# A decoder layer on one core: 512-column projection matmuls, other operand roles in the plain heads, a split last scatter and earlier bias tables

## What was changed

- Projections and output projection: the high and low activations lie side by side in one tile, and one matmul of 512 columns takes both for the high weights. Its two halves lie in two halves of a PSUM bank, which VectorE adds. VectorE now takes all projection blocks out of PSUM; ScalarE took q and v before.
- Plain heads: VectorE scales the probabilities by the reciprocal of their sum, v is the stationary operand, and the head's output comes out transposed.
- The last four experts: the first three are scattered while the last one's weights come; the last one's output is left in four row groups, and each group is scattered by products of 32 rows. The last load is split in two.
- Start: bias tables are loaded over ScalarE's queue and made first; ScalarE copies and stores the rows; they are spread in two parts (first six heads, then the rest). Sums of squares of x come from a second copy of x (`x_tok`, 2 MB) by ScalarE, not from GpSimd and TensorE.
- The experts' sigmoid is one ScalarE instruction; it was an exponential there and an addition and a reciprocal on VectorE.

```diff
-LOADS_LAST = LOADS_END
+LOADS_LAST = LOADS_END[:-1] + [(FILLS_IT - 2, 1), (FILLS_IT - 1, 1)]
 ...
+            def both_sums(b, w, moving, start, stop):
+                return mm(bank[b][:, :].rearrange("p (i t) -> p i t", i=2), w, moving, start=start, stop=stop,
+                          skip_group_check=True)
 ...
-                    mm(o, hi[:, k, :], uhi[:, k, :], start=k == 0, stop=False)
-                    mm(o, hi[:, k, :], ulo[:, k, :], start=False, stop=False)
-                    last = mm(o, lo[:, k, :], uhi[:, k, :], start=False, stop=k == KT - 1)
+                    both_sums(b, hi[:, k, :], u2[:, :, k, :], k == 0, k == KT - 1)
+                    last = mm(bank[b][:, 0:S], lo[:, k, :], uhi[:, k, :], start=False, stop=k == KT - 1,
+                              skip_group_check=True)
 ...
-                nc.scalar.copy(v_raw if b == "v" else qkv[b][buf], bank[DENSE_BANK[n % 2]][:, 0:S]).then_inc(qv_taken, 1)
+                last = V.tensor_reduce(dst, by_sum(DENSE_BANK[n % 2]), AX.X, ALU.add)   # VectorE, q, k and v
 ...
-                V.tensor_tensor(h[:, m, :], bank[OUT_BANK[m % 4]][:, 0:S], h[:, m, :], ALU.add).then_inc(h_ready, 1)
+                link(V.tensor_tensor(h[:, m, :], with_lo, h[:, m, :], ALU.add))
+                V.tensor_tensor(h[:, m, :], with_hi, h[:, m, :], ALU.add).then_inc(h_ready, 1)
 ...
+                if STEPS[a][0] != "diff":
+                    mm(bank[6][:, 0:S], v[:, 0:P], probsT[:, 0:S], start=True, stop=False, skip_group_check=True)
+                    mm(bank[6][:, P:S], v[:, P:2 * P], probsT[:, S:S + P], start=False, stop=True, skip_group_check=True)\
+                        .then_inc(outT_ready, 1)
+                    return
 ...
             def first_projections():
+                bias_tables()
                 for i in range(PIECES):
                     project_pass(0, hi_of, uhi, 4 * i, 4 * i + 4)
-                for i in range(PIECES):
                     project_pass(0, hi_of, ulo, 4 * i, 4 * i + 4)
-                bias_tables()
                 pe.wait_ge(whi_ready, 1)
-                project_pass(1, hi_of, uhi)
+                for k in range(KT):
+                    both_sums(DENSE_BANK[1], blk(hi_of(1))[:, k, :], u2[:, :, k, :], k == 0, k == KT - 1)
 ...
+                        if last_it and x == QUAD - 1 and quarter == 0:
+                            scatter(QUAD - 1)
 ...
+                for i in range(4):
+                    if i % 2 == 0:
+                        pe.wait_ge(last_o4, i // 2 + 1)
+                    for q in range(QUAD):
+                        rows = slice(SLOTS * q, SLOTS * (q + 1))
+                        last = mm(bank[LAST_BANK[i // 2][q]][:, (i % 2) * S:(i % 2 + 1) * S], o4[rows, i * P:(i + 1) * P],
+                                  selgT4[rows, :], start=True, stop=True)
 ...
-                    nc.scalar.activation(esig, bank[x % 2][:, 0:P], ACT.Exp, scale=-1.0).then_inc(esig_ready, 1)
+                    nc.scalar.activation(sig, bank[x % 2][:, 0:P], ACT.Sigmoid).then_inc(sig1_ready, 1)
 ...
-            sp.dma_start(bias_rows, bias_row.unsqueeze(1).broadcast_to([HEADS, P, REL])).then_inc(rows_spread, 16)
+            spread_rows(0, 0, half)
+            spread_rows(0, HEADS - DIFF_HEADS, HEADS - DIFF_HEADS + half)
+            fill_dense(5)
+            sp.dma_start(router[:, :, :], A["router"].rearrange("p (k e) -> p k e", e=NR)).then_inc(router_loaded, 16)
+            fill_dense(6)
+            spread_rows(1, half, HEADS - DIFF_HEADS)
+            spread_rows(1, HEADS - DIFF_HEADS + half, HEADS)
```

More of the change, by code:

```diff
@@ L129 @@
 assert sorted(ORDER) == list(range(HEADS))
+FIRST_BIAS = 6
+assert sorted(ORDER[:FIRST_BIAS]) == [*range(FIRST_BIAS // 2),
+                                      *range(HEADS - DIFF_HEADS, HEADS - DIFF_HEADS + FIRST_BIAS // 2)]
 def head_plan():
@@ L161 @@
     START.append(len(PROJ) + 2 if _i == 0 else max(START[-1] + 2, len(PROJ)))
-OUT_AT = [n + 3 for n in START]
+OUT_AT = [n + 2 + (step[0] == "diff") for n, step in zip(START, STEPS)]
+DIFFS = [sum(step[0] == "diff" for step in STEPS[:a]) for a in range(HEADS)]
+assert STEPS[-1][0] != "diff" and all(m < n for m, n in zip(OUT_AT, OUT_AT[1:]))
 NMAX = [sum(1 + (step[0] == "diff") for step in STEPS[:a]) for a in range(HEADS)]
@@ L209 @@
 NG = D // GROUP
-GATE_BANK = [(0, 1), (5, 6), (2, 3), (0, 1)]
+GATE_BANK = [(2, 5), (3, 6), (0, 1), (2, 5)]
+LAST_BANK = [(2, 3, 4, 7), (5, 6, 0, 1)]
 HT_BANK = [4, 7]
@@ L217 @@
 WARM = 8
-SUM_BANK = {0: 3, 1: 4}
+SUM_BANK = 4
 SUM_AT = P
@@ L255, in layer @@
         wlo = [place(f"wlo{i}", [P, SLOT], A_AT + 8 * KB * i, F32R) for i in range(8)]
[L257 to L263, removed]
+        u2 = place("u2", [P, 2, KT, S], U_AT, F32R)
+        y2 = place("y2", [P, 2, HEADS, S], Y_AT, F32R)
+        g2 = place("g2", [P, 2, KT, S], Y_AT, F32R)
+        uhi, ulo, yhi, ylo, ghi, glo = (v[:, i, :, :] for v in (u2, y2, g2) for i in range(2))
+        x_tok = place("x_tok", [P, TT, D], Y_AT)
         choice_t = place("choice_t", [P, 2 * REL], Y_AT + 16 * KB)
@@ L292, in layer @@
         rs = sb("rs", [P, 2, TT])
+        x_sums = sb("x_sums", [P, TT])
         part_sums = sb("part_sums", [P, 2, TT, NG])
@@ L461, in layer @@
         scatter_filled = sem("scatter_filled")
+        last_o4 = sem("last_o4")
+        last_filled = sem("last_filled")
         scatter_taken = sem("scatter_taken")
@@ L502, in fill_landed, with halves, by_sum @@
             eng.wait_ge(slot_loaded[pos], before_it + 16 * seen)
+        def halves(b):
+            return bank[b][:, 0:S], bank[b][:, S:2 * S]
+        def by_sum(b):
+            return bank[b][:, :].rearrange("p (i t) -> p t i", i=2)
         def block_done(eng, n):
@@ L529, in _, with spread_rows @@
             sp.dma_start(lam[:, :, :], A["lam"].rearrange("p (n c) -> p n c", n=4)).then_inc(lam_loaded, 16)
[L530 to L536, removed]
+            fill_dense(3)
+            sp.dma_start(x_tok[:, :, :], A["x_tok"].rearrange("p (t d) -> p t d", t=TT)).then_inc(x_tok_loaded, 16)
+            fill_dense(4)
+            def spread_rows(part, h0, h1):
+                sp.dma_start(bias_rows[h0:h1], bias_row[h0:h1, :].unsqueeze(1).broadcast_to([h1 - h0, P, REL]))\
+                    .then_inc(rows_spread[part], 16)
+            half = FIRST_BIAS // 2
             for i in range(2):
                 sp.wait_ge(rows_stored[i], 16)
-            sp.dma_start(bias_rows, bias_row.unsqueeze(1).broadcast_to([HEADS, P, REL])).then_inc(rows_spread, 16)
+            spread_rows(0, 0, half)
[5 more added lines that the diff above has]
+            spread_rows(1, HEADS - DIFF_HEADS + half, HEADS)
             fill_dense(7)
@@ L624, in _ @@
             n_add = 0
[L627 to L635, removed]
             pool.wait_ge(cst_loaded, 16)
@@ L669, in _ @@
                 if m == KT - 1:
-                    last.then_inc(acc_ready[1], 1)
+                    last.then_inc(acc_ready, 1)
                     break
@@ L694, in split_hi @@
                 nc.scalar.copy(hi_of(n)[:, :], staging(n)).then_inc(whi_ready, 1)
+            act.dma_start(choice, A["choice"]).then_inc(table_loaded, 16)
+            act.wait_ge(table_masked, 1)
+            act.dma_start(table[0:BUCKETS, :], A["rel_bias"]).then_inc(table_loaded, 16)
             act.wait_ge(scalar_set, 1)
@@ L699, in _ @@
             for i in range(PIECES):
+                if i == PIECES // 2:
+                    for b, n in enumerate((SWA_HEADS, HEADS - SWA_HEADS)):
+                        act.wait_ge(rows_filled, b + 1)
+                        nc.scalar.copy(rows_t[0:n, b * REL:(b + 1) * REL], bank[5 + b][0:n, 0:REL])\
+                            .then_inc(rows_copied, 1)
+                    for b, (h0, h1) in enumerate(((0, SWA_HEADS), (SWA_HEADS, HEADS))):
+                        act.wait_ge(rows_copied, b + 1)
+                        act.dma_start(bias_row[h0:h1, :], rows_t[0:h1 - h0, b * REL:(b + 1) * REL])\
+                            .then_inc(rows_stored[b], 16)
                 act.wait_ge(x_loaded[i * X_PIECES // PIECES], 16)
@@ L766, in _ @@
                     split_hi(j + 3)
+                if j == 0:
+                    act.wait_ge(x_tok_loaded, 16)
+                    for t in range(TT):
+                        nc.scalar.activation(x_tok[:, t, :], x_tok[:, t, :], ACT.Square, accum_out=x_sums[:, t:t + 1])\
+                            .then_inc(x_squared, 1)
                 if j == 1:
@@ L796, in four_experts @@
                     nc.scalar.copy(hidT, bank[4][:, 0:P]).then_inc(hidT_ready, 1)
+                    if last_it and x == QUAD - 1:
+                        break
                     act.wait_ge(ring_used, it * FILLS_IT + (RING + (x + 1) * FILLS_X))
@@ L808, in _ @@
                 four_experts(it, False)
-            four_experts(more * BLOCKS + (BLOCKS - 1), False)
+            four_experts(more * BLOCKS + (BLOCKS - 1), False, True)
             turns = more * BLOCKS + BLOCKS
```

(148 more changed lines are left out.)

79 lines of the change are left out of this document (32 added, 47 removed).

## The computation

```python
u = rms_norm(h, g_mix)
proj = u @ w_in                      # 2048 x 5120: q, k, v of 16 heads
ya = swa_sink_attention(...)         # 6 heads, window 128, sinks     ("plain")
yb = moba_attention(...)             # 4 heads                        ("plain")
yc = diff_attention(...)             # 6 heads, two softmaxes, then rms_norm of the output
# every head adds bias_tab[rel_bucket(dist)] to its logits
h = h + concatenate([ya, yb, yc]) @ w_out
h = h + hier_moe(rms_norm(h, g_ffn)) # 32 experts: (silu(x @ w1) * (x @ w3)) @ w2, weighted, added to its tokens
h = h + sigmoid(rms_norm(h, g_ple) @ w_ple_gate) * (p @ w_ple_proj)
return rms_norm(h, g_final)
```

## Baseline

| what | value |
|---|---|
| median of 3 runs | 1410.02 us (1409.95 to 1411.97) |
| profiled execution, its own time | 1411.74 us |
| its span | 1409.9 us, mean granted clock 0.896 |
| busy in the span | PE 1087.4, PEld 754.8, DVE 470.0, ACT 283.7, POOL 64.1 us |
| moved by DMA | 492.77 MB, mean 349 GB/s |
| chain that ended last | PE 51%, DMA 42%, DVE 4%, issue 2%, ACT 1% |

### One profiled run, no edit

How to read it: one execution, slowest core, us unless ns; L and a number is a source line. 1 busy time by engine, 2 the same in 40 slices (tenths; PEclk the granted TensorE clock), 3 DMA queues, 4 the chain that set the end, 5 groups by cost and what they waited for, 6 DMA issues and landing times.

```text
span 1409.9 us, 21858 instructions
## 1 busy us (share of the span) xinstructions
PE 1087.4 (77%) x9534; PEld 754.8 (54%) x9534; DVE 470.0 (33%) x798; ACT 283.7 (20%) x473; POOL 64.1 (5%) x72
## 2 busy tenths in 40 slices
PE   8999999999997776586485576567558657755997
PEld 7999999999963442252252243224225223412885
DVE  7666575453431211131031021113103112111864
ACT  6445454432111000000000000000000000001652
POOL 3200000033200000000000000000000000000000
PEclk9999999999999887797898798889879778878999
DMA  9844445467599999999999999999999999999731
GB/s 345 306 173 162 158 162 184 151 242 304 190 397 427 435 425 433 431 430 428 428 430 432 431 431 428 432 431 431 429 430 435 430 432 423 427 427 424 297 108 60
DMA packets 36280, 492.77 MB, mean 349 GB/s; under 512 B 4171, under 2 KB 6363, under 8 KB 7548
## 3 DMA queue, kind: packets, MB, share of 16 engines
q1 hardware_dynamic: 35452, 489.80, 83.8%
q0 software_dynamic: 768, 2.10, 0.5%
HBM read 489.76 MB, written 5.27 MB: 351 GB/s over the span
## 4 chain that ended last, share of the span: by engine, by line
PE 51%; DMA 42%; DVE 4%; issue 2%; ACT 1%; DVEq 0%; SPq 0%; POOL 0%; POOLq 0%; ACTq 0%
DMA ring_a<-in_w 27%; DMA ring_y<-in_w 12%; PE bank L1524 9%; PE bank L1600 5%; PE bank L1566 5%; PE bank L1324 5%; PE bank L1326 5%; PE bank L1325 5%; PE bank L1513 4%; PE bank L1582 4%; PE bank L1397 2%; PE bank L1399 2%; PE bank L1398 2%; DMA bias_rows<-bias_row 1%; DMA ring_a<-in_w_out 1%
## 5 line engine op out<-in xcount | busy, mean ns | idle before, releaser
L1524 PE MATMUL bank<-ring_a,tokT 128*32 128x256 f32 x2048 | 162.8, 485 | 118.1 <-DMA ring_a<-in_w 118.1
L1524 PEld LDWEIGHTS bank<-ring_a,tokT 128*32 128x32 f32 x2048 | 76.6, 137 | 206.6 <-DMA ring_a<-in_w 138.6
L897 DVE TENSOR_TENSOR wlo<-ring_a,whi 128x2048 fp32r<-128x2048 f32 x71 | 165.9, 2347 | 50.0 <-ACT whi L694 50.0
L1324 PE MATMUL bank<-uhi,whi 128*128 128x256 f32 x608 | 175.2, 288 | 0.0
L1326 PE MATMUL bank<-uhi,wlo 128*128 128x256 f32 x608 | 172.0, 283 | 0.0
L1325 PE MATMUL bank<-ulo,whi 128*128 128x256 f32 x608 | 171.9, 283 | 0.0
L1177 DVE TENSOR_SCALAR work<-work 128x128 f32<-128x128 f32 x32 | 7.3, 227 | 449.6 <-ACT work L792 449.6
L694 ACT CAST whi<-ring_a 128x2048 fp32r<-128x2048 f32 x71 | 135.2, 1907 | 92.2 <-DMA ring_a<-in_w_out 35.9
L792 ACT ACTIVATE work<-bank 128x128 f32<-128x128 f32 x32 | 8.9, 277 | 609.9 <-PE bank L1524 609.9
L1324 PEld LDWEIGHTS bank<-uhi,whi 128*128 128x128 f32 x608 | 116.5, 192 | 0.1
L1325 PEld LDWEIGHTS bank<-ulo,whi 128*128 128x128 f32 x608 | 116.5, 192 | 0.0
(11 more groups left out here) (204 smaller groups left out, 1304.5 us busy)
## 6 DMA issues: line engine op xcount, KB each, us to landing
ring_a<-in_w SPq DMA_DIRECT2D x24, 4096.0 KB, 32.7
ring_a<-in_w SPq DMA_DIRECT2D x45, 2048.0 KB, 30.2
ring_u<-in_w SPq DMA_DIRECT2D x24, 2048.0 KB, 30.2
ring_y<-in_w SPq DMA_DIRECT2D x24, 2048.0 KB, 33.3
ring_u<-in_w SPq DMA_DIRECT2D x12, 4096.0 KB, 30.1
ring_y<-in_w SPq DMA_DIRECT2D x12, 4096.0 KB, 35.0
ring_a<-in_w_in SPq DMA_DIRECT2D x40, 1024.0 KB, 5.0
ring_a<-in_w_out SPq DMA_DIRECT2D x16, 1024.0 KB, 4.8
```

Of the source, the lines that this page charges most:

```text
L897: V.tensor_tensor(lo_of(n)[:, :], staging(n), hi_of(n)[:, :].bitcast(F32), ALU.subtract)\
L1324: mm(o, hi[:, k, :], uhi[:, k, :], start=k == 0, stop=False)
L1524: last = mm(bank[x % 2][SLOTS * j:SLOTS * (j + 1), 0:2 * P] .rearrange("p (m f) -> p m f", m=2), tokT[:, 4 * quarter + k, SLOTS * x:SLOTS ...
```

## Timing with the edit

Change in run time: +0.98%.

| | before | after |
|---|---|---|
| median | 1410.63 us (1409.35 to 1412.33, 6 runs) | 1424.62 us (1423.45 to 1426.13, 6 runs) |
| ratio after/before | | 1.0098, 95% interval 1.0085 to 1.0111 |
| span of the profiled execution | 1409.9 us | 1423.4 us |
| busy PE, DVE, ACT | 1087.4, 470.0, 283.7 us | 1067.5, 463.2, 273.8 us |

The kernel became 1.0% slower, though TensorE has 20 us less to do. Parts 1 and 2 of the page after: a slice is 35.6 us, and in the second one (36 to 71 us) PE is busy 4 tenths, the granted clock is at 7 tenths and the DMA share at 7.

A forecast was written before the change was run, and what follows sets the result against it. TensorE was taken to bound the kernel from 20 to about 390 us, DMA until the last expert weight, then TensorE; 11.6 + 2 + 3 + 2 + 1 - 2 = 17.6 us gained gave 1392.4 us, range 1384 to 1402 us.

The forecast's parts named there:

- The kernel is bound by TensorE from 20 to 390 us, and the start gives 3 us: Start: table products and copies leave the place before block 1, and interleaved passes give 3 us; TensorE bounds until 390 us.
- A pair of 256 columns as one of 512 saves 13 ns, 11.6 us in all: Projections and output projection: 240 ns pairs become 227 ns matmuls, 13 ns x 896 over 56 blocks, 11.6 us gained.
- Plain heads, 2 us: Ten plain heads each lose one 128-column product's worth and two transposes, about 0.2 us; 2 us gained in all.
- The end, 2 + 1 us: Behind the last weight: cheaper scatter products give 2 us (4 if overlapping, else nothing); the halved last load gives 1 us.
- VectorE becomes the bound, as the strongest way to a loss, or costs 2 us: Projection blocks: VectorE's PSUM reads cost 2 us of stalls; as the bound, 34 us lost, about 1426 us; slower: 0.04.
- The expert stream moves as a whole: From about 400 us to the last expert weight, DMA-bound at 430 GB/s: fixed length, simply moves with its start.

## Review

### Why the prediction was wrong

The forecast was 1392.4 us, a gain of 18 us; measured were 1424.6 us, a loss of 14 us. **The main cause is the shape of the bias-row spreads.** One DMA that wrote 16 heads x 128 copies became four with 3, 3, 7 and 3 heads outermost. Each ran on as many of the 16 DMA engines as it had heads (share of engines' time 19.9% = 3.2 engines, and 45.5% = 7.3). At 65 ns a packet that is, by an estimate, some 33 us of packets on three engines instead of 8 us on all. SyncE's queue was held for 12.5 and 13.3 us by their issues, and the weight blocks behind them were late. TensorE stood idle for 12.6 and 11.5 us and came back at half clock each time. With the same four spreads at the same places but the 128 copies outermost (wide spreads, below), the kernel took 1402.8 us, 22 us less (24.3 us in the profiled span), and so was faster than the kernel before (1411.3 us). With only the four narrow spreads, 3 or 7 heads outermost, put into the kernel before, that took 1430.5 instead of 1411.3 us; the last of them landed 33.9 us after the first issue began. (There TensorE waited 17.8 us for the bias rows themselves; in the change it waited for the weight blocks behind them.) With the narrow spreads moved behind weight block 7 the changed kernel took 1419.6 us, 5 us less than with them ahead of blocks 5 and 7, but still 17 us more than with wide ones, so their place is not the cause.

Step by step (the stretches are from profiled executions):

- **"The kernel is bound by TensorE from 20 to 390 us, and the start gives 3 us": the step that failed.** I read the DMA rate of 175 GB/s at 150 to 200 us and took the start for the same regime. From 20 to 60 us the DMA of the kernel before was at a share of 0.94 to 0.97 already (lines below, the last but one figure), and the bias rows took no line in the sum, though the diff changed both their order and their outermost dimension. The first head's logits came 10.2 us later instead of 3 us earlier, and the blocks of the heads took 6 us more than before. With wide spreads the start did give 2.7 us.

```profile
20.00:40.00 20.00, 20.00 (x166) 19.73 (x165) 19.36 (x14) 11.20 (x9) 13.98 (x4) 1.00 0.97 335
40.00:60.00 20.00, 19.48 (x162) 19.09 (x162) 10.69 (x20) 8.24 (x14) 4.86 (x5) 1.00 0.94 376
```

- **A pair of 256 columns as one of 512 saves 13 ns, 11.6 us in all: mechanism right, size half.** In the output projection's undisturbed steps a block takes 6.00 against 6.20 us, 12.5 ns for each pair. But undoing it alone on top of wide spreads cost 5.3 us (8.2 us in the spans, of which some 2 us are other differences behind the output projection): 5.4 us in 35 blocks of the heads, and nothing in the 16 blocks of the output projection, which lasted 103 us in every kernel. There a weight block that lands 15 us after its issue sets the pace, and TensorE's longer wait for it (2.7 against 1.8 us in all) is followed by half clock. A stage in which TensorE is "busy throughout" on average can still have one DMA that a faster TensorE will run into.
- **Plain heads, 2 us: it fits, and was spent.** With wide spreads and 256-column matmuls the stretch of the heads lasted 234.5 us as before, 2.0 us of it a wait for a weight block that the kernel before did not have. The term was not tested alone.
- **The end, 2 + 1 us: size right, but the clock takes part of it.** From the first product on the last expert weights to the end of the kernel it is 108.2 us instead of 110.7 us, 2.5 us less. The last product group takes 1.07 us, and the 16 scatter products of 32 rows overlap (2.01 instead of 7.74 us). But where the gate product of the kernel before followed the scatter at once, it now waits 2.4 us for additions and scaling; 0.8 us of this is ScalarE's cast of a gate block that stands ahead of the first scaling. Behind that wait TensorE ran at half clock, from about 1322 to 1325 us, and the first 120 gate matmuls took 29.1 instead of 27.3 us with no further wait. In two of the other kernels with this end the scatter too ran at half clock (3.8 us), and the same stretch took 109.6 and 111.2 us: there little or nothing of the gain was left.
- **VectorE becomes the bound, as the strongest way to a loss, or costs 2 us: neither.** From 150 to 200 us it was busy 35.4 us before and 37.3 us after, where the forecast made it 41 us, and with wide spreads TensorE had no wait from 100 to 200 us. The time of that rival, 1426 us, is near the measured one by chance; its mechanism took no part.
- **The expert stream moves as a whole: right.** From the end of the output projection to the end of the kernel the span is 1023 us with the change and 1026 us before, so the loss ahead of it arrived at the end in full.

With wide spreads the time was still 10 us above the forecast. In the profiled span they gained 10.8 us of the 17.6 us of the sum: 2.7 us at the start, 5.4 us in the blocks of the heads, nothing in the output projection and 2.8 us behind it. 6 us of the gap are the 512-column term. Another 2 to 3 us are DMA at the start: loading only an eighth of the second copy of x (and leaving the rest out of the sum) removed the last waits of 1.1 and 1.9 us there and brought the end of the output projection 2.5 us forward; the median fell by 4 us to 1398.8 us, but the ranges overlap, so that this reaches the total was not shown. The rest was not tested.

### What to carry to other kernels

Read the access pattern of every DMA that a diff rewrites, its outermost dimension first: in this kernel 3 and 7 rows there meant 3 and 7 engines of 16, and what stood behind in the queue came late, though 13 engines stood idle. When a compute stage is made faster, look in it for the single transfer that already ended a wait, however small; in this case that wait and the half clock behind it kept all that 16 blocks should have gained. Price each stage's start by its own rows, since the average of the stage hides it.

### What the runs showed of the hardware

- A DMA from DRAM to DRAM with 3 rows outermost used 3.2 of 16 engines (share 19.9%), one with 7 rows 7.3, at 65 ns for each packet of 1,536 B. Four such DMAs with 3, 3, 7 and 3 rows were done 33.9 us after the first issue began, which fits the same three engines for all. Their issues held SyncE's queue for up to 36.3 us; the same bytes with 128 rows outermost held it for 1.3 + 8.7 us.
- fp32r matmuls of 512 columns follow each other at 227 ns (120 in 27.25 us) where two of 256 take 240 ns (419 in 50 us).
- TensorE at half clock (1.2 GHz) came back from the waits of 12.6 and 11.5 us with one pair of a 512- and a 256-column matmul every 0.64 us; at full clock (2.4 GHz) a pair took 0.35 us. A wait of 2.1 us in the output projection and one of 2.4 us ahead of the gate product were followed by the same half clock.
- 16 float32 products of 256 columns took 2.01 us when their stationary rows lay in four groups of 32, and 7.74 us with 128 rows each, 3.9 times as long, both at full clock. The Trainium skill, page "TensorEngine Tiling (Array Packing)", section "Theoretical Speedup", gives up to 4 times for a dimension of 32 or less; the trace agrees.
